# Order of the two head halves in the mLSTM products: alternated against one half after the other

## The diff under test

In three places the two halves of a pair (`g`) were alternated in the innermost loop or the one above it. Afterwards all products of one half come first, and then all of the other. Products, operands, output banks and semaphore counts stay the same; `grams` goes over all four pairs in a half before it changes, and the other two change the half once within a pair.

```diff
                 def grams(t):
                     pe.wait_ge(qk_tk, 2 * (t + 1))
-                    for p in range(PAIRS):
-                        for g in range(2):
+                    for g in range(2):
+                        for p in range(PAIRS):
                             mm = mmul(bank[:, 5 - g, p * P:(p + 1) * P], qT[g * 64:(g + 1) * 64, p, :], kT[g * 64:(g + 1) * 64, p, :], start=True, stop=True)
                     mm.then_inc(qk, 1)
...
-                    half = lambda g: slice(g * 64, (g + 1) * 64)
-                    for p in range(PAIRS):
-                        pe.wait_ge(spread, p + 1)
-                        for g in range(2):
-                            mmul(hbs(2 * p + g), attT[:, 2 * p + g, :], va[:, 2 * p + g, :], start=True, stop=False)
+                    for h in range(H):
+                        p, half = h // 2, slice(h % 2 * 64, h % 2 * 64 + 64)
+                        if h % 2 == 0:
+                            pe.wait_ge(spread, p + 1)
+                        mmul(hbs(h), attT[:, h, :], va[:, h, :], start=True, stop=False)
                         for b in range(NB):
-                            for g in range(2):
-                                mm = mmul(hbs(2 * p + g), big[half(g), b, :], Ss[half(g), b, p, :], start=False, stop=b == NB - 1)
-                        mm.then_inc(spread_used, 1)
+                            mm = mmul(hbs(h), big[half, b, :], Ss[half, b, p, :], start=False, stop=b == NB - 1)
+                        if h % 2:
+                            mm.then_inc(spread_used, 1)
...
                     for p in range(PAIRS):
                         pe.wait_ge(spread, PAIRS + p + 1)
-                        for b in range(NB):
-                            for g in range(2):
+                        for g in range(2):
+                            for b in range(NB):
                                 mm = mmul(bank[g * 64:(g + 1) * 64, SST[b // 2], b % 2 * VA:(b % 2 + 1) * VA], big[:, b, g * 64:(g + 1) * 64], va[:, 2 * p + g, :],
                                           start=True, stop=True)
                         mm.then_inc(stp, 1)
```

## The program it belongs to

```python
b = jnp.cumsum(fc, axis=-1)
d = jnp.where(causal, b[..., :, None] - b[..., None, :] + ic[..., None, :], -jnp.inf)
g = b + m[..., None]
mt = jnp.maximum(g, d.max(-1))
w_inter = jnp.exp(g - mt)
att = jnp.exp(d - mt[..., None]) * jnp.einsum('bhtd,bhjd->bhtj', qc, kc)
num = w_inter[..., None] * jnp.einsum('bhvd,bhtd->bhtv', c, qc) + jnp.einsum('bhtj,bhjv->bhtv', att, vc)
den = w_inter * jnp.einsum('bhd,bhtd->bht', n, qc) + att.sum(-1)
h = num / jnp.maximum(jnp.abs(den), jnp.exp(-mt))[..., None]
...
c = dec[..., None, None] * c + jnp.einsum('bhj,bhjv,bhjd->bhvd', w_state, vc, kc)
n = dec[..., None] * n + jnp.einsum('bhj,bhjd->bhd', w_state, kc)
```

## The kernel as it stood

| | |
|---|---|
| time, median of 3 | 4320.9 us (4316.54 to 4321.03) |
| profiled execution | 4321.03 us, span 4318.8 us |
| TensorE matmul busy | 3806.8 us (88%) |
| VectorE busy | 2763.9 us (64%) |
| ScalarE busy | 1006.7 us (23%) |
| GpSimd busy | 1551.9 us (36%) |
| mean granted clock of TensorE | 0.933 |
| `grams`, L2698 | 80 instructions, median 272 ns |
| `sample_numerators`, L2739 | 128 instructions, median 273 ns |
| `sample_states`, L2749 | 128 instructions, median 422 ns |

### Profiler output for the unedited kernel

How to read it: one execution, slowest core, us unless ns; L and a number is a source line. 1 busy time by engine, 2 the same in 40 slices (tenths; PEclk the granted TensorE clock), 3 DMA queues, 4 the chain that set the end, 5 groups by cost and what they waited for, 6 DMA issues and landing times. The chain is left out here.

```text
span 4318.8 us, 50665 instructions
## 1 busy us (share of the span) xinstructions
PE 3806.8 (88%) x17166; PEld 2825.2 (65%) x17166; DVE 2763.9 (64%) x6184; ACT 1006.7 (23%) x2810; POOL 1551.9 (36%) x1332
## 2 busy tenths in 40 slices
PE   9798958888899989989898789968999899898986
PEld 4477844454777767767676544546777677676765
DVE  0155532222599988887776713355999888877767
ACT  0132201121122245431010012211222555310100
POOL 0021213332035365565554300000263665655543
PEclk9898879898999999989999899978999999899998
DMA  3100057775569799999999675413697999999996
GB/s 131 43 16 17 28 162 188 205 209 162 196 235 345 296 388 417 416 410 376 396 395 397 253 269 174 161 59 140 238 350 295 389 417 416 404 388 395 402 392 250
DMA packets 374218, 1168.40 MB, mean 271 GB/s; under 512 B 36914, under 2 KB 163523, under 8 KB 345994
## 3 DMA queue, kind: packets, MB, share of 16 engines
q0 software_dynamic: 159920, 570.80, 34.5%
q1 hardware_dynamic: 187386, 518.08, 32.9%
q10 hardware_dynamic: 26656, 76.29, 4.6%
HBM read 1091.93 MB, written 68.59 MB: 269 GB/s over the span
## 5 line engine op out<-in xcount | busy, mean ns | idle before, releaser
L2046 POOL DMA_INDIRECT peer_ru<-in_u_rows,peer_expert x512 | 803.0, 1568 | 1659.0 <-DVE peer_dot L2355 812.9
L2124 PE MATMUL peer_bank<-peer_xT,peer_u 128*128 128x288 f32 x4096 | 1029.4, 409 | 1.6 <-ACT peer_held L2251 1.6
L2124 PEld LDWEIGHTS peer_bank<-peer_xT,peer_u 128*128 128x128 f32 x4096 | 774.4, 192 | 205.4 <-issue 3.3
L2345 DVE SCALAR_TENSOR_TENSOR y<-peer_rv,peer_weight,y 128x1024 f32<-128x1024 f32 x512 | 656.7, 1283 | 80.2 <-issue 50.4
L2355 DVE CUSTOM_DVE_ANT_0 peer_ru<-peer_ru,x 128x1024 f32<-128x1024 f32 x512 | 623.4, 1218 | 39.4 <-DMA peer_ru<-in_u_rows,peer_expert 39.2
L2054 POOL DMA_INDIRECT peer_rv<-in_v_rows,peer_expert x512 | 538.0, 1051 | 229.4 <-issue 145.1
L2175 PE MATMUL peer_bank<-peer_u,region 128*128 128x288 f32 x1664 | 428.1, 421 | 62.4 <-DMA region<-in_v 62.4
L2175 PEld LDWEIGHTS peer_bank<-peer_u,region 128*128 128x128 f32 x1664 | 327.9, 198 | 160.0 <-DMA region<-in_v 67.1
L2175 PE MATMUL peer_bank<-region,peer_u 128*128 128x288 f32 x1536 | 376.4, 406 | 0.0
L2197 ACT ACTIVATE peer_act_g<-peer_dot 128x1 f32<-128x1 f32 x512 | 103.5, 202 | 1151.8 <-DVE peer_dot L2355 1142.8
L2494 DVE TENSOR_TENSOR peer_hidden<-peer_hidden,peer_bank 128x288 f32<-128x288 f32 x496 | 221.0, 451 | 225.9 <-PE peer_bank L2175 224.4
(11 more groups left out here) (519 smaller groups left out, 4917.6 us busy)
## 6 DMA issues: line engine op xcount, KB each, us to landing
peer_u<-in_uT SPq DMA_DIRECT2D x128, 1024.0 KB, 9.1
peer_u<-in_v SPq DMA_DIRECT2D x32, 2048.0 KB, 12.6
region<-in_v SPq DMA_DIRECT2D x32, 2048.0 KB, 14.0
mlstm_w_in<-in_w_in_o SPq DMA_DIRECT2D x30, 1792.0 KB, 7.3
mla_keys<-in_keysT SPq DMA_DIRECT2D x256, 144.0 KB, 5.2
mla_vals<-in_cache_ckv POOLq DMA_DIRECT2D x256, 128.0 KB, 5.1
peer_held<-in_wq SPq DMA_DIRECT2D x16, 2048.0 KB, 8.2
scratch_early<-peer_hidden ACTq DMA_DIRECT2D x50, 576.0 KB, 9.7
```

Of the source, the lines that this page charges most:

```text
L2046: pool.indirect_dma_start(ru[:, n % U_ROWS, :], None, u_rows, bass.IndirectOffsetOnAxis(ap=expert[:, T, k:k + 1], axis=0)).then_inc(ru_in[ ...
L2124: mm = mmul(bank[:, UNIT_BANKS[i], 0:TD], u[:, h % URING, i % 2, k, :], xT[:, k, :], start=k == 0, stop=k == KD - 1)
L2345: V.scalar_tensor_tensor(out=y[:, T, :], in0=rv[:, n % V_ROWS, :], scalar=weight[:, n:n + 1], in1=y[:, T, :], op0=ALU.mult, op1=ALU.add).t ...
```

## A guess before measuring

The prediction took the sample tile to be bound by VectorE and TensorE taking turns, with TensorE's time paid in full. Numerators 7.4, state products 2.1 and score products 2 us made 11.5 us more: 4332.5 us, between 4325 and 4344.

## Timing with the edit

Slower: a run takes 0.8% more time than it did.

The changed kernel took 4360.7 us (median of 5; 4345.2 to 4364.6) against 4320.9 us (median of 5; 4313.2 to 4324.7): ratio 1.008, 95% interval 1.0059 to 1.010. These medians differ by 39.8 us; the ratio stands for about 35 us and its interval for 25 to 43 us. Eleven executions of the changed kernel are on record in all, and their median is 4353.9 us, 33.0 us above 4320.9. The profiled execution took 4361.26 us, its span 4359.5 us.

What follows compares the result with a forecast made beforehand.

Steps and rivals of the forecast that it cites:

- the state products: Sample tile: first pair +1.4 us, second +0.7, third and fourth no change if the clock is kept; 2.1 us more.
- the score products: Five tiles of 16 products at 53 ns more, 4.2 us, half counted since VectorE does not wait: 2 us.
- which wait is paid: Sample tile: VectorE and TensorE take turns, so every microsecond of TensorE's 32 instructions per pair is paid.
- the halves overlap only when alternated: Products: 58 ns start to start alternated, 111 ns within one half; 1.7 us more per pair, about double at half clock.
- the clock in the numerators: Sample numerators: first pair at low clock +3.5 us, second meeting full clock +0.5, two more +1.7 each; 7.4 us more.
- a clock kept by a busier engine: State products: third and fourth pairs serial at full clock take 3.7 us, no change from 3.71 us at clock 0.50.
- a lasting low clock: State products: if the clock falls to 0.50, pairs two to four cost about 3 us more each; total near 21 us.
- The way out that I named: Not slower: weight loads set the pace, state products gain some 3 us; 4318 us. Chances: faster 0.05, within 0.2% 0.26.

## Review

### Why the prediction had the direction right and the size wrong

I had forecast 11.5 us more, 7.4 of them in the sample numerators, 2.1 in the state products and 2 in the score products; the medians lie 39.8 us apart.

**The main cause.** The changed kernel is slower (ratio 1.0059 to 1.010; 30.7 us in the mLSTM layer by the traces) mainly because in the sample tile TensorE's products with 64 rows, done one half after the other, run almost without overlap and at half clock for nearly the whole of the stage. The stage of the sample numerators grew from 20.1 to 40.5 us with a granted clock of 0.57 in the first pair and 0.50 (1.2 GHz) in the three others, though TensorE was busy for 9.00 of 10.30 us in each of these. With only the numerators in the new order the kernel took 4347.7 against 4319.4 us (ratio 1.0027 to 1.0075) and the layer was 25.0 us longer. With the whole change but the numerators put back the kernel took 4328.0 us, and the layer was 3.3 us longer, against 4353.5 us and 33.7 with the whole change on the same chip.

**Right: which wait is paid.** I said that VectorE and TensorE take turns in the sample tile, so that TensorE's time is paid in full. VectorE's waits for TensorE in the two stages rose from 18.7 to 47.5 us, by 28.8 us, and the mLSTM layer by 30.7 us.

**Right: the halves overlap only when alternated.** I had read 58 ns from start to start for alternated halves and 111 ns for one half. The score products went from 59 to 96 ns on average. The state products in the new order and at full clock took 3.35 us for 32 instructions, (3.35 - 0.27) / 31 = 99 ns. Both averages take in the change of the half, around which some instructions overlap; within a half the traces have 106 to 112 ns. With the numerators serial on all 128 rows 16 instructions took 1.95 us, 112 ns, and serial 64-row numerators entered at full clock had 112 ns as well. The Trainium skill, "TensorEngine Tiling (Array Packing)", section "Key Properties", says that different tiles can run weight loads and matmuls in parallel; the 58 ns of alternated halves and the 112 ns within one half agree. Priced by this alone, the step was sound: when the numerators went one half after the other but each product used all 128 rows (with the other head's keys added to the sums), the stage grew by 3.9 us, 1.6 us in each of the two pairs that were at full clock before, where I had put 1.7.

**Wrong: the clock in the numerators, 7.4 us forecast, 20.4 us measured.** This is the step that failed. I let the clock come back for the second pair (+0.5 us) and put the third and fourth at +1.7 us each, because the kernel before had shown it: 0.54, 0.58, 1.00, 1.00. But there both halves worked at once. With one half at a time the clock was 0.57, 0.50, 0.50, 0.50. The first pair cost 3.2 us more, near the 3.5 that I had put; the second cost 4.7, and the third and fourth, which took 10.3 us instead of 4.0, 6.3 us more each. I had expected a busier TensorE to be back at full clock; the busy time does not show how much of the array works. With all 128 rows in use, in the same order and at the same pace of the instructions (214 ns from start to start at the low clock in both), the clock came back in the first pair, and the stage took 23.9 us instead of 41.3: 17.4 us go with the 64 idle rows. Entering the stage at 1.00, with whole-array products ahead of it, did not help: the first pair kept it, the second had 0.59, the third 0.50.

The Trainium skill, "TensorE: Matmul & The Clock Gate", section "What's actually happening", has it that "the default state is throttled, and activity releases the throttle". The traces agree that work brings the clock back, but the busy time of the profile does not tell where: a TensorE busy for 8.90 of 8.90 us with 64 rows stayed at 0.50, and one busy for 5.70 of 5.80 us with 128 rows had 0.73 in that stretch and 1.00 in the next.

**Wrong: the state products, 2.1 us forecast, 8.4 us measured** (first spread to first denominator copy, 23.7 against 32.1 us). Here I had reckoned with a clock kept by a busier engine. With only these products in the new order, and entered at full clock, the layer was 3.7 us longer: TensorE took 3.35, 4.85, 3.35 and 4.79 us at clocks of 1.00, 0.78, 1.00 and 0.77, where the alternated order had 1.98, 2.97, 3.71 and 3.71 us at 1.00, 0.81, 0.50 and 0.50. So the clock held in two pairs of the four, better than before, but not in all. The other 4.8 us (32.1 against 27.3) came with the low clock at the entry, left by the numerators: even alternated, the state products took 25.9 us behind serial numerators, with 3.71 us of TensorE at 0.50 in each pair. I had priced a lasting low clock only for this stage, and had reached near 21 us in all by it; the stage that lost most by it was the other one.

**Near: the score products, 2 us forecast.** They are 0.55 us longer a tile at full clock. After four tiles the changed kernel was 0.8 us later, but up to the first spread of the numerators it was 1.8 us later. Over the eight traces that stretch, from the layer's start, took 393.2 to 394.0 us in the three traces with these products in the new order, and 391.0 to 392.6 us in the five others. So about 2 us were paid, and the rest went into time in which TensorE waited anyway.

**The way out that I named did not happen.** I had named a pace set by weight loads, with little loss from the serial order, and state products that gain some 3 us from a kept clock. The first is excluded by the 112 ns within a half against 58 ns; and with the state products alone in the new order the layer was 3.7 us longer, not shorter.

**The sum.** Numerators 20.4, state products 8.4 and the rest of the mLSTM about 1.9 us make the 30.7 us of the layer. The other 10.0 us by which the two profiled spans differ lie in code that is the same in both, 7.4 us ahead of the layer and 2.6 us behind it. Over eight traces, one of the kernel before, two of the changed one and five of the experiments, the layer began between 2468.0 and 2480.5 us, late in the first profile of the changed kernel and at 2468.3 us in the second, and what follows the layer took 1371.0 to 1377.2 us, 1371.3 in the kernel before and 1376.5 with the state products alone changed. So the 7.4 us are the spread between executions; whether one or two microseconds are added behind the layer can't be told from it. The ratios of the two measurements of the whole change, 1.0059 to 1.010 and 1.0041 to 1.0091, both hold the 31 us of the layer (1.007).

What stays open: the run on 128 rows changes two things together, the rows that work and whether the array is addressed in halves or whole. Alternated halves are also addressed as 64 rows and got the clock back, which speaks for the rows at work; a run that separates the two was not made. That 64 columns lose the clock in part and 64 rows altogether is seen, not explained: the two stages also differ in how long TensorE waits between the pairs (2.78 against 1.32 us). And when the clock comes back varies between executions of the same code: the alternated numerators took 17.6 us in one trace and 20.1 us in two, so differences of 2 or 3 us between single traces are not to be read closely.

### What to carry to other kernels

Products that use half of TensorE's rows or columns are to be issued with the halves alternating: here, in float32 with 128 or 129 columns, an instruction then came every 58 ns at full clock instead of every 106 to 112 ns within a half. Before pricing such an order by its serial pace, look at the granted clock of the stretch and ask whether the array will still be filled as in the rows that show the clock returning; a busy share alone does not tell. And price the clock also in the stage behind, which inherits it.

### What the runs showed of the hardware

- 64-row products in one half at a time, with only the numerators in the new order: granted clock 0.50 for the 40 us of the stage, with TensorE busy for 87% to 100% of each pair. Entered at 1.00, the clock was lost within the second pair (0.59, then 0.50).
- The same number of products on 128 rows, in the same order, with the same pauses and the same pace (112 ns from start to start at full clock, 214 ns at half): 0.73 in the first pair and 1.00 from the second on.
- 128-row products in one half of the columns: the clock fell and returned from pair to pair, 1.00, 0.78, 1.00, 0.77; with the two halves alternated it was 1.00, 0.81, 0.50, 0.50.
- At half clock the start-to-start time of serial 64-row products of 129 columns was 214 to 217 ns; alternated halves at half clock had taken 3.71 to 3.81 us for 32 instructions of 0.42 us, 106 to 109 ns from start to start on average.
